# Order of turns, memory products and key copies at four seams of a two-block transformer kernel

## What was changed

The first turns of x (`h2T`) go to banks in another order; three row tiles are turned for six of the eight columns before the last row tile is there, and the last tile follows. A memory product (piece 4) stands between the two halves of the scores of the second window (`scores(1)`), with piece 5 behind them. The first low part of the memory stands before the squares of `g_tok`, no longer after two of them. The copies of the last memory group stand after two of the mixed columns in place of before them. Two of the four copies of the turned keys are made by VectorE, after its additions of the output product.

```diff
-    ("h2T", KT, 1), ("in2", 16, 1), ...
+    ("h2T", (2, 0, 5, 3, 6, 4, 1, 7), 1), ("in2", 16, 1), ...
@@ TensorE
-            turn_rows("h2T", x, 1)
-            def scores(n):
+            def turn_tile(t, m):
+
+                return pe.transpose(ps[:, banks["h2T"].place(t), m * P:(m + 1) * P], x[:, m, t * P:(t + 1) * P], ident)
+
+            pe.wait_ge(row_ready, MT - 1)
+            for t in range(KT - 2):
+                bank("h2T", t)
+                pe.nop().then_inc(settled, 1)
+                for m in OUT_TILES[0:3]:
+                    turn_tile(t, m)
+            pe.wait_ge(row_ready, MT)
+            for t in range(KT - 2):
+                filled("h2T", t, turn_tile(t, OUT_TILES[3]))
+            for t in (KT - 2, KT - 1):
+                turn("h2T", t, [x[:, m, t * P:(t + 1) * P] for m in range(MT)])
+            def scores(n, between=None):
                 stage = score_stage(n)
                 for v in range(2):
+                    if v and between is not None:
+                        between()
...
-            beside_scores, beside_weights = ((4, 5), (7,), (10, 11), ()), ((6,), (8, 9), (12,), (13,))
+            beside_scores, beside_weights = ((), (7,), (10, 11)), ((6,), (8, 9), (12,), (13,))
             for n in range(MT):
-                if n < MT - 1:
+                if n == 0:
+                    scores(1, between=lambda: memory(4))
+                    memory(5)
+                elif n < MT - 1:
                     scores(n + 1)
-                memory(*beside_scores[n])
+                    memory(*beside_scores[n])
@@ ScalarE
-            def take_T(stage, col):
+            def take_T(stage, col, beside=None):
...
                     act.activation(actT[:, 0, t, :], o, ACT.Copy, **kw).then_inc(actT_hi, 1)
+                    if t == 1 and beside is not None:
+                        beside()
...
-            memory(3)
-            take_T("mixT", TAPS + 6)
+            take_T("mixT", TAPS + 6, beside=lambda: memory(3))
...
-            for c in range(4):
+            for c in range(2):
                 take("xkT", c, xkT[:, 2 * c:2 * c + 2, :].rearrange("p q n -> p (q n)"), done=xkT_ready)
@@ VectorE
+            memory_low(0)
             for m in range(MT):
                 own(dve.tensor_tensor_reduce(out=sq_junk[:, m, :], in0=g_tok[:, m, :], in1=g_tok[:, m, :], scale=1.0, scalar=0.0,
                                              op0=ALU.mult, op1=ALU.add, accum_out=st_ms[:, m:m + 1]))
-                if m == 1:
-                    memory_low(0)
...
             add_out("out2", vc_ready)
+            for c in (2, 3):
+                own(dve.tensor_copy(xkT[:, 2 * c:2 * c + 2, :].rearrange("p q n -> p (q n)"), full("xkT", c)))
+                own.wait()
+                drained("xkT", c, dve.nop())
+                dve.nop().then_inc(xkT_ready, 1)
             low_T("hqT", 8, TAPS + 4)
```

More of the change, by code:

```diff
@@ L168 @@
     ("out", GROUP_A + GROUP_B, 1),
-    ("h2T", KT, 1), ("in2", 16, 1), ("qkT", (0, 1, 2, 3, 0), 1), ("memT", (1, 2, 3, 0), 1), ("attn0", 4, 1), ("sguw", (4, 5), 1),
+    ("h2T", (2, 0, 5, 3, 6, 4, 1, 7), 1), ("in2", 16, 1), ("qkT", (0, 1, 2, 3, 0), 1), ("memT", (1, 2, 3, 0), 1), ("attn0", 4, 1), ("sguw", (4, 5), 1),
     ("sgu", (4, 5, 2, 3), 1), *[(f"mem{j}", (6, 7), 1) for j in range(4)], *[stage for n in range(MT) for stage in attention_banks(n)],
```

## The program it belongs to

```python
mem_n = rms_norm(mem, norm_mem)                      # 256 memory rows
h = rms_norm(x, norm_mix)
q, k, v, u, g = pieces of h @ w_in                   # u and g through gelu
attn = sliding_window_attention(q, k, v, sinks)      # 4 blocks of 128, 8 heads
sg = spatial_gating(u, g, sgu_norm, sgu_w, sgu_b)
mixed = jnp.concatenate([rms_norm(attn, out_norm_attn), rms_norm(sg, out_norm_sgu)], axis=-1)
x = x + mixed @ w_out
# cross attention: keys mem_n @ w_ck, values mem_n @ w_cv
x = x + memory_cross_attention(rms_norm(x, norm_cross), mem_n, w_cq, w_ck, w_cv, cq_norm, ck_norm, w_co)
x = x + hierarchical_moe(rms_norm(x, norm_ffn), w_router_group, w_router_expert, w1, w3, w2)
```

## Where the time went without the edit

| | before |
|---|---|
| median of 3 runs | 1713.59 us |
| profiled execution, own time | 1713.0 us |
| its span | 1711.0 us |
| mean granted TensorE clock | 0.985 |
| TensorE matmul busy | 1623.5 us (95%) |
| VectorE busy | 1041.1 us (61%) |
| ScalarE busy | 872.5 us (51%) |
| GpSimd busy | 729.1 us (43%) |
| share of the chain that ended last: TensorE, DMA, VectorE | 62%, 19%, 10% |

### Its profile

One profiled execution on the slowest core, in us unless ns is written; L12 is line 12 of the kernel. 1 busy time (PEld: TensorE's weight loads), 2 busy tenths in 40 slices (PEclk: granted clock), 3 DMA queues, 4 the chain that ended last, 5 costly groups with the idle time before them and its releaser, 6 DMA issues.

```text
span 1711.0 us, 22672 instructions
## 1 busy us (share of the span) xinstructions
PE 1623.5 (95%) x7116; PEld 1217.9 (71%) x7116; DVE 1041.1 (61%) x1452; ACT 872.5 (51%) x1231; POOL 729.1 (43%) x886
## 2 busy tenths in 40 slices
PE   4999999999999999998989999986999999999997
PEld 4788888777878788777868888673665665665654
DVE  6775754370312336332466554346999999999986
ACT  4554533433223333234455335332877877877774
POOL 0789997444435357434556544110122222222211
PEclk9999999999999999999999999997999999999999
DMA  9343444143131154532213221346999999999994
GB/s 332 99 128 101 142 142 172 51 151 102 54 105 49 50 186 171 196 123 94 99 49 119 85 89 59 95 200 228 399 405 399 400 405 401 398 386 381 383 383 159
DMA packets 135427, 340.99 MB, mean 199 GB/s; under 512 B 14597, under 2 KB 66061, under 8 KB 110522
## 3 DMA queue, kind: packets, MB, share of 16 engines
q1 hardware_dynamic: 127938, 320.71, 50.5%
q0 software_dynamic: 5200, 8.41, 2.2%
q10 hardware_dynamic: 2215, 10.93, 1.6%
HBM read 329.78 MB, written 18.87 MB: 204 GB/s over the span
## 4 chain that ended last, share of the span: by engine, by line
PE 62%; DMA 19%; DVE 10%; issue 4%; ACT 3%; POOL 0%; DVEq 0%; SPq 0%; POOLq 0%; ACTq 0%
DMA ring<-in_w 17%; PE ps L784 17%; PE ps L786 16%; PE ps L785 16%; PE ps L756 6%; PE ps L766 2%; DVE parts L2444 2%; PE ps L1158 1%; DVE act_parts L2444 1%; PE ps L1038 1%; DMA ring<-in_w_ada 1%; DMA arena<-in_attn_sinks 1%; ACT parts L1629 1%; PE ps L1139 1%; DVE arena L2484 0%
## 5 line engine op out<-in xcount | busy, mean ns | idle before, releaser
L2557 POOL TENSOR_TENSOR parts<-ring,parts 128x256 fp32r<-128x256 f32 x688 | 532.4, 807 | 506.2 <-ACT parts L1255 501.6
L1255 ACT CAST parts<-ring 128x1024 fp32r<-128x1024 f32 x174 | 180.6, 1048 | 362.7 <-PE ps L786 330.2
L784 PE MATMUL ps<-parts,act_parts 128*128 128x512 f32 (+2 forms) x832 | 327.4, 393 | 5.6 <-DVEq L1750 2.3
L785 PE MATMUL ps<-parts,act_parts 128*128 128x512 f32 (+2 forms) x832 | 322.2, 387 | 0.0
L786 PE MATMUL ps<-parts,act_parts 128*128 128x512 f32 (+2 forms) x832 | 322.0, 387 | 0.0
L784 PE MATMUL ps<-act_parts,parts 128*128 128x512 f32 x640 | 251.9, 394 | 4.1 <-DVEq L1846 4.0
L785 PE MATMUL ps<-act_parts,parts 128*128 128x512 f32 x640 | 249.7, 390 | 0.0
L786 PE MATMUL ps<-act_parts,parts 128*128 128x512 f32 x640 | 249.6, 390 | 0.0
L784 PEld LDWEIGHTS ps<-parts,act_parts 128*128 128x128 f32 (+1 forms) x832 | 150.2, 180 | 71.1 <-issue 28.9
L1629 ACT CAST parts<-ring 128x1024 fp32r<-128x1024 f32 x144 | 144.6, 1048 | 77.2 <-PE ps L786 71.5
L786 PEld LDWEIGHTS ps<-parts,act_parts 128*128 128x128 f32 (+1 forms) x832 | 150.2, 181 | 39.1
(11 more groups left out here) (296 smaller groups left out, 2427.4 us busy)
## 6 DMA issues: line engine op xcount, KB each, us to landing
arena<-in_w SPq DMA_DIRECT2D x96, 1024.0 KB, 13.3
ring<-in_w SPq DMA_DIRECT2D x96, 1024.0 KB, 15.2
ring<-in_w_in SPq DMA_DIRECT2D x30, 1024.0 KB, 7.3
ring<-in_w_in SPq DMA_DIRECT2D x34, 512.0 KB, 5.6
ring<-in_w_ada SPq DMA_DIRECT2D x12, 1024.0 KB, 10.4
ring<-in_w_ret_out SPq DMA_DIRECT2D x8, 1024.0 KB, 6.3
ring<-in_w_out SPq DMA_DIRECT2D x8, 1024.0 KB, 7.7
ring<-in_w_in SPq DMA_DIRECT2D x16, 256.0 KB, 4.0
```

The lines of the kernel that those rows point to most:

```text
L784: pe.matmul(o, lhs[1], rhs[0], start=start, stop=False)
L785: pe.matmul(o, lhs[0], rhs[1], start=False, stop=False)
L1255: act.copy(parts[:, g % 4, 0, :], ring[:, st.place(j), k * 1024:(k + 1) * 1024]).then_inc(dense_hi, 1)
L2557: pool.tensor_tensor(parts[:, g % 4, 1, lo:hi], ring[:, st.place(j), k * 1024 + lo:k * 1024 + hi], parts[:, g % 4, 0, lo:hi].bitcast(F32), ...
```

## Forecast, written ahead of the run

TensorE was taken to bound the dense products, and relays between TensorE, ScalarE and VectorE the seams; -1.4 + 2.4 - 0.3 - 1.8 gave about -1.1 us, so 1712.5 us, between 1708.0 and 1716.5.

## Timing with the edit

Change in run time: +0.21%.

The changed kernel takes 1717.9 us (median of 11 runs, 1716.59 to 1719.92) against 1713.91 us before (11 runs): a ratio of 1.0021, with a 95% interval of 1.0014 to 1.0029. It is slower by some 4 us. The profiled execution took 1717.42 us, its span is 1715.6 us, the mean granted TensorE clock 0.984.

The account below looks back on a forecast made before the run.

Parts of the forecast that it names:

- The turns of x: Turns of x: 18 of 32 move into TensorE's 4.31 us of idle time, first product starts earlier; gain about 1.4 us.
- The scores: Around the scores: memory product fills a 1.59 us wait, but its bank empties late, half clock follows; loss about 2.4 us.
- The first low part of the memory ahead of the squares: Stretch around the scores: its input cast begins only at 865.31, so VectorE starts some 0.6 us later.
- Mixed columns: At the mixed columns: two go ahead of the memory copies, turns into the last two banks wait; gain about 0.3 us.
- key copies: Before the first column at 1007.13: VectorE takes ScalarE's last two copies in parallel; gain 1.6 to 2.0 us.
- The way to a slower end: Around the scores: VectorE's delay adds a second half-clock idle stretch, loss 6 us, turns give nothing; 1717.3 us, slower chance 0.15.

## Review

### Why the prediction was wrong

The forecast was 1712.5 us, between 1708.0 and 1716.5, with no measurable difference; the kernel took 1717.9 us, 0.21% more than before. The main cause is the new order of the PSUM banks of the turned x. The second token tile of the next product (in2, x times its input weights) still went to bank 1, where the new order puts column 6, and VectorE empties the columns one after the other, 1.07 us apart. TensorE therefore stopped for 3.65 us right after its first six matmuls, and the granted clock fell to 0.50 behind the stop. With that order alone in the old kernel the time was 1717.99 us against 1713.23 (1.0030, interval 1.0018 to 1.0041). With the whole change kept and in2's banks arranged so that no tile meets a late bank, it was 1712.81 against 1713.67 (0.9992, 0.9982 to 1.0002).

- **The turns of x: the step that failed.** The prediction gave this seam a gain of 1.4 us for turns moved into TensorE's idle time, with the words that "the work up to the next seam follows TensorE". It looked at what the first product needs and not at which bank the second one needs. The first product did start earlier, by 0.56 us counted from ScalarE's last squares ahead of the turns, and by 1.48 us with the banks arranged, so the gain itself was rightly sized; the 0.92 us between the two were lost because the first tile, too, got the bank of a later column (1 instead of 0). But the scores of the attention's first window, the next seam, began 4.71 us later than before; with the banks arranged, 0.90 us earlier. The order cost 5.6 us by that pair of traces: 4.43 us up to the first matmul of the second token tile, 1.18 us behind it, where matmuls ran at half clock. The remaining 14 turns took 3.03 us, more than the 2.8 us foreseen as the most; the first product waited for a drain and not for them.
- **The scores: right mechanism.** The prediction had 2.4 us of loss: the memory product's bank is emptied only after the exponentials, TensorE waits, runs at half clock, and VectorE's mask waits for the second half of the scores. All of it is in the trace of the changed kernel: 3.36 us of idle time, matmuls of 0.63 us behind it, and 2.06 us of wait on VectorE. The stretch from the first window's scores to the third's took 46.19 us against 43.99, but it took 44.93 with the bank order alone changed, so two traces of it can differ by 0.9 us with the same instructions. With the memory product alone put back in the changed kernel this stretch was 1.33 us shorter and the time 1717.11 us (1.0026), no resolved gain; with the banks arranged, putting it and the first low part of the memory back shortened the stretch by 1.5 us and took the time from 1712.81 to 1709.44 us. The bank order, at 4.8 us alone, costs more than this loss, whose size is only bounded, by about 0 and 3.4 us.
- **The first low part of the memory ahead of the squares: the delay right, its price not.** VectorE was to start 0.6 us later, and that was charged to the end of the stretch. VectorE did begin 0.68 us later: 7.22 us after ScalarE's first gelu of the last in2 group (870.58 - 863.36), against 6.54 (865.38 - 858.84). But the low part was shorter there (0.97 us against 1.20), and by the start of the second window's mask only 0.13 us were left (36.65 against 36.52). TensorE's wait for these low parts moved from 1.94 us ahead of the first memory piece to 2.68 us ahead of the second.
- **Mixed columns and key copies: right.** Foreseen were 0.3 and 1.8 us of gain; measured were 0.33 from the third window's scores to the first product of the mixed columns (out2, 52.51 to 52.18) and 1.51 from there to the first product behind the key copies (xq, 50.56 to 49.05), just under the 1.6 to 2.0 us that the key copies were given.
- **The way to a slower end** that the prediction named was a loss of 6 us around the scores, with nothing from the turns, so 1717.3 us (6 less 0.3 and 1.8 us gives 1717.5). The end came out there, but by another road, and that the number lies close is luck. The chance of 0.15 for a slower end was too low for a change that renumbers the buffers of a stage.

By the seams the loss is 4.71 + 2.20 - 0.33 - 1.51 = 5.07 us at the first xq product. The medians of the whole time differ by 4.0 us, and the interval of their ratio stands for 2.4 to 5.0 us. From the start of that product to the end the code is the same in every run, yet took between 698.7 and 701.1 us in the seven traces, so the microsecond between the two sums needs no cause of its own.

### What to carry to other kernels

When a stage's buffers are renumbered, read the order in which they come free against the order in which the next stage asks for them: a stage that starts earlier gains nothing if its second tile waits for the seventh drain. The same holds for work moved into a gap: it fills the gap only if its own buffer is free by then, and the memory product moved into 1.59 us of idle time made 3.36 us of it. Where a sum of small terms predicts no change, look up what the work behind each term waits for next before giving the sum a narrow range.

The Trainium skill, "Perfetto Trace Analysis", section Matmuls, advises rotating independent matmul groups through different PSUM banks so that emptying one overlaps the next. The trace agrees: in the kernel before, the second tile's matmuls started at 782.56 us, while VectorE was still emptying other banks until 786.76. This case adds that rotation is not enough: all eight banks rotated in both orders, and the order alone cost 0.30%.

### What the runs showed of the hardware that was not expected

The clock after a short stop is not the same each time. After 1.94 us of idle time ahead of the first memory product the kernel before ran matmuls of 0.63 us, at half clock; after 1.95 us at the same place, the run with the bank order alone ran them in 0.39 to 0.40 us, at full clock. Later in that run the clock fell at the scores instead, where the second eight score matmuls, after only 0.68 us of idle time, took 3.42 us; in the kernel before they took 2.25 us after 1.59 us. The stretch from the first window's scores to the third's took 44.93 us against 43.99 with the same instructions in the same order. A microsecond between two traces of such a stretch is therefore no proof of a cause.
